# Moving the delta rule's mask and decay products, and the channel mixer's last low halves, from GpSimd to VectorE in an eight-core hybrid block

**Profiler page.** How to read it: one execution, slowest core, us unless ns; L and a number is a source line. 1 busy time by engine, 2 the same in 40 slices (tenths; PEclk the granted TensorE clock), 3 DMA queues, 4 the chain that set the end, 5 groups by cost and what they waited for, 6 DMA issues and landing times. The chain is left out here.

```text
span 1347.2 us, 14424 instructions; the slowest of 8 cores (1329.8 to 1347.2 us)
## 1 busy us (share of the span) xinstructions
PE 1129.7 (84%) x5438; PEld 838.7 (62%) x5438; DVE 1030.0 (76%) x1135; ACT 672.8 (50%) x855; POOL 248.8 (18%) x154
## 2 busy tenths in 40 slices
PE   0467669798989898899888887998999989897976
PEld 0356557687877777787776765756555555555544
DVE  0678859967886866668766767588899889989897
ACT  3612236646545353332223113475776768676766
POOL 2011110021331212133211000000122232323220
PEclk9687779899999998899999888998999999998998
DMA  9798942736564564556558886799999999999991
GB/s 255 236 290 275 300 132 95 207 125 204 169 194 138 183 193 139 184 164 195 189 186 245 275 283 211 249 321 324 325 337 333 330 332 340 333 338 326 334 357 56
DMA packets 149253, 326.81 MB, mean 243 GB/s; under 512 B 6098, under 2 KB 61570, under 8 KB 142974
## 3 DMA queue, kind: packets, MB, share of 16 engines
q1 hardware_dynamic: 146560, 316.06, 72.4%
q0 software_dynamic: 2016, 5.60, 2.0%
q10 hardware_dynamic: 608, 4.23, 0.9%
HBM read 325.31 MB, written 0.56 MB: 242 GB/s over the span
## 5 line engine op out<-in xcount | busy, mean ns | idle before, releaser
L1079 ACT ACTIVATE w_hi<-raw 128x1024 fp32r<-128x1024 f32 x164 | 169.2, 1054 | 150.5 <-DMA raw<-w_in 121.9
L1549 DVE TENSOR_TENSOR w_lo<-raw,w_hi 128x1024 fp32r<-128x1024 f32 x160 | 209.0, 1320 | 42.3 <-ACT w_hi L1079 41.5
L1549 DVE TENSOR_TENSOR w_lo<-raw_ffn,w_hi 128x1024 fp32r<-128x1024 f32 x159 | 211.5, 1359 | 22.7 <-ACT w_hi L1079 22.1
L1079 ACT ACTIVATE w_hi<-raw_ffn 128x1024 fp32r<-128x1024 f32 x176 | 183.6, 1057 | 68.2 <-PE acc L1037 26.3
L594 PE MATMUL acc<-x_hi,w_hi 128*128 128x512 f32 x416 | 175.4, 422 | 10.9 <-DVE w_lo L1549 9.2
L596 PE MATMUL acc<-x_lo,w_hi 128*128 128x512 f32 x416 | 174.7, 420 | 0.0
L598 PE MATMUL acc<-x_hi,w_lo 128*128 128x512 f32 x416 | 172.4, 414 | 0.0
L1589 DVE SCALAR_TENSOR_TENSOR ada_one<-raw,cond,ada_one 128x1024 f32<-128x1024 f32 x97 | 130.1, 1342 | 23.8 <-DMA raw<-w_ada 20.9
L1053 PE MATMUL G<-w_hi,hid 128*128 128x512 f32 x176 | 82.4, 468 | 28.6 <-POOL w_lo L1537 16.9
L1509 POOL TENSOR_TENSOR work<-work,cst 128x512 f32<-128x512 f32 x48 | 74.7, 1564 | 168.5 <-PE G L624 110.4
L594 PEld LDWEIGHTS acc<-x_hi,w_hi 128*128 128x128 f32 x416 | 82.4, 198 | 30.2 <-issue 13.3
(11 more groups left out here) (388 smaller groups left out, 2315.8 us busy)
## 6 DMA issues: line engine op xcount, KB each, us to landing
raw<-w_ada SPq DMA_DIRECT2D x62, 1024.0 KB, 6.1
raw_ffn<-w_up SPq DMA_DIRECT2D x52, 1024.0 KB, 22.4
raw<-w_in SPq DMA_DIRECT2D x49, 1024.0 KB, 7.0
raw_ffn<-w_down SPq DMA_DIRECT2D x26, 1024.0 KB, 23.2
raw<-w_up SPq DMA_DIRECT2D x20, 1024.0 KB, 22.5
kv<-w_ada SPq DMA_DIRECT2D x32, 512.0 KB, 11.2
raw<-w_ada SPq DMA_DIRECT2D x24, 512.0 KB, 10.8
raw_ffn<-w_out SPq DMA_DIRECT2D x10, 1024.0 KB, 16.6
```

The costliest lines, as they stand in the source:

```text
L1079: A(part_at(w_hi, part), src_of(part), ACT.Copy).then_inc(S["hi_ready"], 1)
L1549: TT(part_at(w_lo, part), src_of(part), part_at(w_hi, part).bitcast(F32), ALU.subtract)\
```

**Old kernel.**

| what | value |
|---|---|
| time, median of 3 runs | 1348.38 us (1347.06 to 1403.85) |
| the profiled execution's own time | 1348.98 us |
| its span, slowest core (3) | 1347.2 us |
| spans of the eight cores | 1329.8 to 1347.2 us; core 1: 1346.9 us |
| PE busy | 1129.7 us (84%) |
| DVE busy | 1030.0 us (76%) |
| ACT busy | 672.8 us (50%) |
| POOL busy | 248.8 us (18%) |
| HBM read | 325.31 MB, 242 GB/s over the span |

**Reference program.**

```python
def hybrid_block(x, c, ...):
    mod = silu(c) @ w_ada + b_ada                       # six vectors of 2048
    h = rms_norm(x) * (1 + sc_m) + sh_m
    qkv_a, f_a, qkv_b, a_b, b_b, gate_b = split(h @ w_in)
    o_a = forgetting_attention(...)                     # 8 heads x 128
    q_b, k_b, v_b = silu(causal_dwconv(qkv_b))          # 8 heads x 128
    o_b = gated_delta_rule(l2(q_b), l2(k_b), v_b, g, beta)
    x = x + ga_m * rms_norm(concat(o_a, o_b * silu(gate_b)) @ w_out)
    h = rms_norm(x) * (1 + sc_f) + sh_f
    gate, val = split(causal_dwconv(h @ w_up))          # 2 x 5632
    return x + ga_f * rms_norm((silu(gate) * val) @ w_down)

def gated_delta_rule(q, k, v, g, beta):                 # per chunk and head
    low = where(strictly_lower, (k_beta @ k.T) * decay, 0)
    u, w = solve(low + I, [v_beta, k_beta * exp(gc)])   # unit triangular
    v_new = u - w @ state
    o = q_dec @ state + attn @ v_new
    state = state * exp(g_last) + k_tail.T @ v_new
```

**Patch.** All nine operations of a step go to VectorE. `level_mask` stands one level ahead of its use: masks 0 and 1 behind the first X and behind R, mask l+2 behind the subtraction of level l, with the state's decay behind that of level 1. `BM_t` opens the step, and `vnt_t` follows the new values at once. `on_pool` is gone, so VectorE computes every low half. GpSimd keeps the DMAs of the decay rows, each of which it now issues as soon as `dif_ready` says that `gcb` has been read.

```diff
-        def on_pool(part):
-
-            return 2 * W_FFN + 16 <= part < 2 * N_W - 8 and part % 2 == 1 and ffn_load(part // 2)[2] % 4 == 1
-
         def lo_done(part):
 
-            if on_pool(part):
-                return S["lo_pool"], sum(on_pool(p) for p in range(2 * W_FFN, part + 1))
-            return S["lo_ready"], part + 1 - sum(on_pool(p) for p in range(2 * W_FFN, part + 1))
+            return S["lo_ready"], part + 1
...
-            for n in range(2 * NCK):
+            for n in range(2 * NCK - 1):
                 g, c = n // NCK, n % NCK
-                sc = sct[:, 20 * n:20 * n + 20]
-                pool.wait_ge(S["state_ready"], n + 1)
-                pool.wait_ge(S["fab_dve"], 3)
-                if n:
-                    pool.wait_ge(S["z_done"], n * NL)
-                TT(heads(BM_t), over_heads(cs(C_STR)), over_free(sc[:, 4:8]), ALU.mult).then_inc(S["bm_ready"], 1)
-                pool.wait_ge(S["up_ready"], n + 1)
-                for l in range(NL):
-                    if l >= 2:
-                        pool.wait_ge(S["y_done"], n * NL + l - 1)
-                    TT(heads(Upb[l % 2]), heads(Up_t), over_heads(cs(C_MU + P * (l + 1))), ALU.mult).then_inc(S["upb_ready"], 1)
-                    if l == 1 and c < NCK - 1:
-                        pool.wait_ge(S["ks_done"], n + 1)
-                        TT(heads(S_t), heads(S_t), over_free(sc[:, 16:20]), ALU.mult).then_inc(S["s_decayed"], 1)
-                    if l == 2 and c < NCK - 1:
-                        chunk_rows(n + 1)
                 if c < NCK - 1:
-                    pool.wait_ge(S["vn_ready"], n + 1)
-                    TT(heads(vnt_t), heads(vn_t), over_free(sc[:, 12:16]), ALU.mult).then_inc(S["vnt_ready"], 1)
-                elif g == 0:
+                    pool.wait_ge(S["dif_ready"], n + 1)
+                else:
                     pool.wait_ge(S["qdec_ready"], 1)
-                    chunk_rows(n + 1)
+                chunk_rows(n + 1)
...
-            for part in range(2 * W_FFN, 2 * N_W):
-                if on_pool(part):
-                    pool.wait_ge(S["hi_ready"], part + 1)
-                    TT(part_at(w_lo, part), src_of(part), part_at(w_hi, part).bitcast(F32), ALU.subtract)\
-                        .then_inc(S["lo_pool"], 1)
...
                 bg = background()
+
+                def level_mask(l):
+
+                    if l >= 2:
+                        v.wait_ge(S["y_done"], n * NL + l - 1)
+                    TT(heads(Upb[l % 2]), heads(Up_t), over_heads(cs(C_MU + P * (l + 1))), ALU.mult).then_inc(S["upb_ready"], 1)
+
+                TT(heads(BM_t), over_heads(cs(C_STR)), over_free(sc[:, 4:8]), ALU.mult).then_inc(S["bm_ready"], 1)
                 v.wait_ge(S["step_in"], 16 * (n + 1))
...
                 TT(heads(X_t), over_heads(ident), heads(ta_t), ALU.subtract).then_inc(S["x_ready"], 1)
+                level_mask(0)
                 TT(heads(XT_t), over_heads(ident), heads(XT_t), ALU.subtract)
...
                 TT(R_t, R_t, ta_t, ALU.subtract).then_inc(S["r_ready"], 1)
+                level_mask(1)
                 run(bg, before[1])
...
+                    if l + 2 < NL:
+                        level_mask(l + 2)
+                    if l == 1 and not last_c:
+                        TT(heads(S_t), heads(S_t), over_free(sc[:, 16:20]), ALU.mult).then_inc(S["s_decayed"], 1)
...
                 TT(heads(vn_t), heads(G[0][:, :]), beta, ALU.mult).then_inc(S["vn_ready"], 1)
+                if not last_c:
+                    v.wait_ge(S["vn_ready"], n + 1)
+                    TT(heads(vnt_t), heads(vn_t), over_free(sc[:, 12:16]), ALU.mult).then_inc(S["vnt_ready"], 1)
                 run(bg, 2)
...
-                    if part - 2 * W_FFN >= 4 and not on_pool(part):
+                    if part - 2 * W_FFN >= 4:
                         lo(part)
```

More of the change, by code:

```diff
@@ L338, in build @@
             raw0 raw1 raw2 raw3 raw4 raw5 raw6 raw7 raw8 raw9 raw10 more0 more1 more2
-            hi_ready lo_ready lo_pool w_used ada_step ada_sum_done ada_taken
+            hi_ready lo_ready w_used ada_step ada_sum_done ada_taken
             x_in0 x_in1 x_in2 x_in3 cleared vec_t vec_ready cond_ready x_scaled xt_done xn_ready
```

**Forecast.** TensorE's pace bounds the steps; transfers set the mixer's pace, but trailing computing ends it. Steps -5.8 and mixer -5.6 give 1335.5 us on core 1, 1337.3 with 1.8 around the span, so about 1337; range 1328 to 1351.

**Effect.** Faster: a run takes 0.75% less time than it did.

The changed kernel takes 1340.17 us (median of 5 runs, 1337.74 to 1341.10), the kernel before in the runs beside it 1348.38. The ratio is 0.9925, with an interval from 0.9902 to 0.9949: 0.7% faster, 10 us in 1348, which is within the 2% that count as no change. The profiled execution of the changed kernel is the 1340.17 one.

A forecast was written before the change was run, and what follows sets the result against it.

The forecast's parts named there:

- trail: Mixer: computing ends 13.1 us behind the last landed load on core 1; forecast to fall to 7.5, at best 4.5.
- The mixer's term, -5.6: Channel mixer, core 1: shorter trail ends it 5.6 us earlier, bounds 0 and 8.6, transfers unchanged at 334 GB/s.
- VectorE gets back what it takes over: Mixer: 28 added low halves cost VectorE 32 us, ended blocking returns 32, so it stays about 324 of 360 us.
- The clock: Steps: fewer TensorE clock drops after waits for the tail decay, counted as -1.7 us; fewer drops in the mixer too.
- The sum -5.8: All eight steps: -1.5 - 3.8 (step ends) - 1.8 (head) + 3.0 (levels) - 1.7 (clock) us.
- End of step: State's product starts 1.26 us sooner with the tail decay on VectorE: -1.5 us in steps 0-2, -3.8 in steps 4-6.
- -1.5 - 1.8 + 3.0: Early steps: step ends gain 1.5 us, less blocking at the head gains 1.8, masks and decay at levels cost 3.0.
- The mixer gives nothing: Rival: VectorE at 90% or more keeps the mixer's trail, only the steps gain; 1343 us, chance 0.20.
- main case: Whole kernel: both the steps and the mixer gain, 1337 us (-0.8%), chance 0.48.
- Slower, VectorE late in the first four steps: Rival: masks cost 12.4 us in the first four steps and the mixer's trail stays; 1354 us, chance 0.13.
- Much slower: Rival: VectorE gets nothing back, 68 products in the steps cost 42 us on the path; 1379 us, chance 0.03.
- Larger gain: Rival: trail falls to 4.5 us, levels cost nothing, clock drops less; -19 us, 1330 us, chance 0.16.

The follow-up runs named there:

- third batch: Repeat timing against the kernel before: only the mixer's low halves moved 0.9969, only the steps' operations moved 0.9970, the changed kernel 0.9925.
- first pair: The changed kernel and the kernel before, first timed and profiled beside each other: 1340.17 us against 1348.38, ratio 0.9925.
- tail decay only: The kernel before with only the tail decay product moved to VectorE, right behind the new values: ratio 0.9991, steps 373.6 us.
- the experiment with GpSimd kept busy: The changed kernel with 30 products on GpSimd that nobody waits for, released where its low halves were: ratio 0.9937.

**Why the prediction came out, point by point.**

The forecast was 1337 us (-0.8%), the result 1340.2 (-0.6% of the runs beside it by the medians, -0.75% by the ratio). The sum -11.7 was made for one execution; the ratio gives -10.1 with an interval from -13.2 to -6.9.

**What bounds the kernel.** This held, and more exactly than I had put it. In the table, "both" is 417.2 to 420.0 for every profile whose mixer has GpSimd's low halves, whether the loads took 406.8 or 412.5 us: computing set the pace, and the trail was what the transfers were ahead. With the low halves on VectorE and GpSimd idle, the trail is 5.2 in every profile: transfers set the pace. So the mixer's gain is not a number of the kernel alone. One reading of the forecast does not hold together: it had 6 to 7 landed loads waiting, some 20 us at 3.14 us each, and a trail of 13 us. The trail measured before, 11.5 us, is 3.7 loads, so the computing had far less to catch up than the 16 us of the working. The mean of "both" over the five unchanged mixers is 418.7, so by my estimate the gain is 418.7 - (transfers + 5.2): 6.7 us at the rate of the profile before, and 1.3 at the rate of the third batch (412.2). The times there gave 4 us, with an interval from 0.3 to 8, so they neither confirm nor exclude the 1.3.

**The mixer's term, -5.6, is mis-sized by what it held fixed.** The trail was taken from 13.1 to 7.5 on core 1. By the DMA records it went from 11.5 to 5.1 there, and from 11.5 to 5.2 in the mean: 6.3 us, more than forecast, near the bound of 4.5. But I held the transfers at 334 GB/s. They ran at 330 and took 4.2 us more, so in the first pair only 2 us of the mixer arrive. In the times, two measurements of this part give 0.9985 and 0.9969, -2 and -4 us. The forecast named less than 334 GB/s as what would make it wrong. The rate did fall, by a cause outside the change. So the step that failed is holding the transfers fixed at the rate of one profile, and the term that was mis-sized is the mixer's: -5.6 forecast, -2.1 in the first pair. That the whole still came out near is in part luck, since the trail gave more than forecast and the transfers took it back. In the first pair of profiles the mean core ends only 4.3 us earlier (1337.1 to 1332.8), and the slowest 8.8 earlier: the first new values come 0.6 later, the steps are 5.2 shorter, the stretch from there to when 130 loads are left is 2.8 longer, the mixer is 2.1 shorter, and what is left, some 0.4, is the landing of the last load.

**VectorE gets back what it takes over.** In the mixer this held: 324 of 360 us before and after, low halves at 1.219 in mean. In the steps it got back 25 of 43 us. The rule cited for it (the Trainium skill, "SBUF — State Buffer", "SBUF: two separate sides") agrees with the trace here: with GpSimd idle the mean falls to the free duration, and with GpSimd's products put beside it, it rises to 1.351 again. The other page (the Trainium skill, "Perfetto Trace Analysis", "Optimizing Scalar/DVE Operations"), on offloading between these two, agrees as well: taking the offloading back did not slow the kernel, at 90% of VectorE in the mixer.

**The clock.** In the mixer (940 to 1320 us) the time at the lower level fell from 22.8 us a core (mean) to 1.7. It is worth little: with GpSimd beside, it is 21.4 again, and blocking and clock together lengthen the trail by 1.2 us.
In the steps I took 1.7 us for fewer drops. From 262 to 703 us it is 23.7 us a core before and 22.2 after, so the sum hardly moved. But it moved inside: in the first four intervals it rose from 8.1 to 10.2, and in the last three it fell from 8.3 to 3.5.

**The steps.** The sum -5.8 measured -5.2, but its terms did not. The last three intervals can be taken apart (means over the eight cores; unchanged steps are four profiles, changed steps the five of above):

```
last three intervals   length          TensorE idle    at the lower clock
unchanged steps        140.4 to 141.8  13.6 to 14.1    6.5 to 8.8
tail decay only        139.3           12.6            4.5
changed steps          135.2 to 136.0  9.5 to 10.7     2.9 to 4.9
```

End of step there: -3.8 forecast, -5.7 measured in the first pair (141.7 to 136.0). Of it some 3.5 us are waits of TensorE that went (14.1 to 10.6). The other 2.4 are the clock: 4.8 us less at the level of half the speed. So the waits came out near the forecast, but not by the step that I gave: the tail decay alone takes 1.5 us of TensorE's idle time away, not 3.8, and the rest went with the masks and the other decays. In the first four intervals I had -1.5 - 1.8 + 3.0 = -0.3, and +0.4 was measured. TensorE's idle time there is the same, 21.6 us, and the clock took some 1 us. What the levels cost can't be had apart: the masks moved behind make these intervals 3.0 us shorter in one profile and 0.8 in another. That the terms add up to -5.8 beside -5.2 is luck in part.

Smaller readings. The wait ahead of the state's product was to be under 0.4 us: it is 0.23 in step 0 but up to 2.0 elsewhere (at 642.7 us 1.95, with new values and tail decay in a row on VectorE ahead of it, 0.7 us each); I had read one step's timeline as all of them. Waits of TensorE for the low half (L607) were to go from 7.2 to about 10 and are 8.7. The minimum free of blocking takes 0.43 us and not 0.35. No wait in the mixer is above 1.5 us.

**The rivals.** "The mixer gives nothing" (1343) is out by the trail and by "both" on the same chip. As a forecast of the time it can't be told from the main case in the first pair: its 1343 is 3 us from the 1340.2 measured, and the mixer gave only 2. "Slower, VectorE late in the first four steps" is out: these intervals grew by 0.4 us together, and its idle time ahead of the subtractions fell from 71.0 to 56.7, far from nothing. "Much slower" is out by X's transpose at 0.684. "Larger gain" nearly had its trail (5.2 against 4.5), and its clock in the last three intervals, but not the transfers.

What stays open: why the steps gain 2.8 us more than with the tail decay alone. The last three intervals put 2.0 us of it into TensorE's idle time (12.6 to 10.6). That the masks' blocking is the cause is argued from X's transpose (1.524 to 0.684) and was not tried apart, with the masks moved and the decay left. Nor was it tried whether fewer clock drops follow from the shorter waits or come by themselves.

**What to carry to other kernels.**

Where two engines work in turns on a shared path, count a moved operation at its own duration less what its neighbours lose beside it: 28 low halves of 1.14 us cost VectorE nothing here, while in the steps 18 of 43 us stayed. Before giving such a move a price in time, ask which of computing and transfers is ahead, and by how many loads: the gain ends where the transfers take over, and it then moves with their rate (here, by the estimate above, from 6.7 to 1.3 us for the same edit). To share out a change of under 1%, measure the parts on the same chip and add a length from inside the profile; the times of two batches alone did not settle it. And look at each core before taking a mean: two of eight cores made a difference of 2 us that the edit had not made.

**What was not expected of the hardware.**

In the experiment with GpSimd kept busy, the one that stood was often GpSimd. Its product takes 1.89 us at least, 2.69 in the median and up to 13.57 on core 3, and this one 10.28, while VectorE beside it ran its queue through at full speed until 1014.7. Core 3, VectorE's and GpSimd's timelines:

```profile
1005.67 10.28 POOL L1517 TENSOR_TENSOR cst<-cst 128x1024 f32<-128x1024 f32 x1 [9.72 <-ACT w_hi L1073]
```

```profile
1007.30 1.21 DVE L1529 TENSOR_TENSOR w_lo<-raw_y,w_hi 128x1024 fp32r<-128x1024 f32 x1
1008.44 2.35 DVE L1529 TENSOR_TENSOR w_lo<-y,w_hi 128x1024 fp32r<-128x1024 f32 x2
1010.71 2.35 DVE L1529 TENSOR_TENSOR w_lo<-x_own,w_hi 128x1024 fp32r<-128x1024 f32 x2
...
1014.12 0.68 DVE L2077 TENSOR_TENSOR conv<-nbG,vec 128x512 f32<-128x512 f32 x1
1014.72 2.31 DVE L1529 TENSOR_TENSOR w_lo<-raw_ffn,w_hi 128x1024 fp32r<-128x1024 f32 x1
```

So while VectorE's products follow each other without a gap, GpSimd can be kept out over several of them, and then one of VectorE's takes 2.31 us instead of 1.21 as GpSimd's ends (at 1015.95). VectorE had not paused before it: the operation ahead, 1014.12, reads `nbG`, which TensorE writes. Whether that is what lets GpSimd in was not tried. GpSimd's lateness does not spare VectorE, which still lost 1.06 us to each product. And the rate at which the same loads land, with the DMA engines busy throughout, differed by 1.4% between executions and chips (406.8 to 412.5 us for 129 loads); 5.7 us is more than half of what this whole change was worth.
